# Latent attention begins after half of its keys; weight parts are handed on block by block

### What is the reference?

```python
def _dsa_mixer(h, w_in, kv_norm, w_uk, w_uv, w_o, rel_bias):
    proj = h @ w_in
    q, ckv, iq, ik, iw = jnp.split(proj, A_SPLITS, axis=-1)
    ckv = _rms_norm(ckv, kv_norm)
    ...
        score = jnp.einsum('bhqs,bqh->bqs', jax.nn.relu(idx_logits), iwb.astype(jnp.float32))
        _, sel = lax.top_k(score, topk)
        q_lat = jnp.einsum('bqhd,hdr->bqhr', qb, w_uk) * (A_QK_DIM ** -0.5)
        logits = jnp.einsum('bqhr,bqkr->bhqk', q_lat, kv_sel).astype(jnp.float32)
        logits = logits + jnp.transpose(bias, (0, 3, 1, 2))
        p = jax.nn.softmax(logits, axis=-1).astype(h.dtype)
        o_lat = jnp.einsum('bhqk,bqkr->bqhr', p, kv_sel)
        return jnp.einsum('bqhr,hrd->bqhd', o_lat, w_uv)
    ...
def second_block(...):
    mod = jnp.einsum('bd,lde->lbe', jax.nn.silu(c), ada_w) + ada_b[:, None]
    for i in range(DEPTH):
        sh_t, sc_t, g_t, sh_c, sc_c, g_c = [m[:, None] for m in jnp.split(mod[i], 6, axis=-1)]
        h = x * (1.0 + sc_t) + sh_t
        y = _dsa_mixer(...) if i % N_MIXERS == 0 else _diff_mixer(...)
        x = _layer_norm(DN_ALPHA * x + (1.0 + g_t) * y, ln_g[i, 0], ln_b[i, 0])
        h = x * (1.0 + sc_c) + sh_c
        y = _sqrelu_mlp(h, mlp_w1[i], mlp_w2[i])
        x = _layer_norm(DN_ALPHA * x + (1.0 + g_c) * y, ln_g[i, 1], ln_b[i, 1])
```

### What was edited?

Three things change. The parts of the weights are formed, counted and given back by blocks and not by halves of a unit (the helpers `half_used` and `halves_at` become `block_used` and `blocks_at`; the places that call them move one level in). Latent attention starts its quads after its first half of keys; both tiles of values and the second half of the keys are made in the first quads, the second query product follows the turned key weights, and the ring's place of the key weights is given back at their last transpose. Slabs of `ada_w` move: in the first two layers behind the product that follows each level, and in differential attention from quads 4 to 6 to quads 6 to 9; some fills take the other PSUM buffer.

```diff
-            def half_used(ins, *names):
-
-                ins.then_inc(S("half_used"), 1)
-                value = bump("half_used")
+            def block_used(ins, *names):
+
+                ins.then_inc(S("block_used"), 1)
+                value = bump("block_used")
                 for name in names:
-                    finished(name, (S("half_used"), value))
+                    finished(name, (S("block_used"), value))

             def finished(name, event):
                 done[name] = event
-                halves_at[name] = count.get("half_used", 0), count.get("w_used", 0)
+                blocks_at[name] = count.get("block_used", 0), count.get("w_used", 0)
...
                     if lv in ADA_LEVELS:
-                        ada(2)
+                        ada_close()
                     elif lv == 3:
                         ada_close(in_lin=True)
                     c, first, k0 = parts[lv]
                     linear_part(f"f{L}{c}", w, first, HALF, hT, k0)
+                    if lv in ADA_LEVELS:
+                        ada(2, close=False)
...
-            for n in range(2):
-                linear_feat(f"s0q{n}", w, n * HALF, hT)
-
+            linear_feat("s0q0", w, 0, hT)
             slot = take((slice(0, HALF), I["a_w_uk_2"][0].rearrange("h d r -> (h d) r").rearrange(
                 "(k p) r -> p k r", p=P)))
             uk = slot.rearrange("p a b -> p (a b)").rearrange("p (k r) -> p k r", k=KT)
...
                 ps = open_tmp(f"s0wuk{r}").rearrange("p a b -> p (a b)")
                 for k in range(KT):
                     mm = pe.transpose(ps[:, k * P:(k + 1) * P], uk[:, k, r * P:(r + 1) * P], ident[:])
-                close_tmp(mm, f"s0wuk{r}")
-            wait_read("s0ckvT")
-            slot = take((0, "wuv"), (1, "wuv"))
-            uv = slot.rearrange("p a b -> p (a b)").rearrange("p (r n) -> p r n", r=2)
-            for i in range(NT):
-                ps = open_lin(f"s0v{i}")
-                for c in range(2):
-                    for r in range(2):
-                        mm = pe.matmul(ps[:, c, :], ckvT[:, r, i * P:(i + 1) * P], uv[:, r, c * HALF:(c + 1) * HALF],
-                                       start=(r == 0), stop=(r == 1))
-                if i == 0:
-                    mm.then_inc(S("s0v0_full"), 1)
-                    finished("s0v0", (S("s0v0_full"), 1))
+                if r == 0:
+                    close_tmp(mm, f"s0wuk{r}")
                 else:
-                    finished("s0v1", used(mm))
-            wait_read("s0wuk0", "s0wuk1")
-            for h in range(2):
+                    finished(f"s0wuk{r}", used(mm))
+            linear_feat("s0q1", w, HALF, hT)
+            reserve(HALF, (slice(0, HALF), win(I["a_w_o_2"][0], 0, HALF, 0)))
+
+            def keys_of(h):
+
                 ps = open_tmp(f"s0k{h}")
                 for c in range(4):
                     for r in range(2):
...
                                        wukT[:, r, (4 * h + c) * P:(4 * h + c + 1) * P], ckvT[:, r, :],
                                        start=(r == 0), stop=(r == 1))
                 close_tmp(mm, f"s0k{h}")
-            wait_read("s0q0", "s0q1", "s0k0", "s0k1", "s0v0", "s0v1")
+
+            wait_read("s0ckvT", "s0wuk0", "s0wuk1")
+            keys_of(0)
+            uv = []
+
+            def values_of(i):
+
+                def part(half):
+                    if i == 0:
+                        slot = take((0, "wuv"), (1, "wuv"))
+                        uv.append(slot.rearrange("p a b -> p (a b)").rearrange("p (r n) -> p r n", r=2))
+                    ps = open_lin(f"s0v{i}", 1 - half if i else half)
+                    for c in range(2):
+                        for r in range(2):
+                            mm = pe.matmul(ps[:, c, :], ckvT[:, r, i * P:(i + 1) * P], uv[0][:, r, c * HALF:(c + 1) * HALF],
+                                           start=(r == 0), stop=(r == 1))
+                    if i == 0:
+                        mm.then_inc(S("s0v0_full"), 1)
+                        finished("s0v0", (S("s0v0_full"), 1))
+                    else:
+                        finished("s0v1", used(mm))
+                return part
+
+            wait_read("s0q0", "s0q1", "s0k0")
             heads = (lambda t: lambda g, j, a: t[a * HD:(a + 1) * HD, 2 * g + j, :])

             def stage_first(n):
...
                     stage(number, SLAB_PLACES[place] if place < 3 else [levelmask[:].rearrange("p l t -> p (l t)")[
                         :, 0:HALF], at(6, HALF), at(6.5, HALF), at(7, HALF)], done[free])

-            reserve(HALF, (slice(0, HALF), win(I["a_w_o_2"][0], 0, HALF, 0)))
             attention("s0", quads_16, heads(qT), heads(kT),
                       lambda b, head: vv[:, b, head * HD:(head + 1) * HD], HD, QUAD, (Pq_second, pT_second),
-                      {10: [lambda half: output_turned("s0", 0)]}, lag=2,
-                      after={n: (lambda n=n: (ada(2), stage_first(n))) for n in ADA_QUADS})
+                      {0: [values_of(0)], 1: [values_of(1)],
+                       3: [lambda half: wait_read("s0v0", "s0v1", "s0k1")], 10: [lambda half: output_turned("s0", 0)]},
+                      lag=2, after={0: lambda: keys_of(1),
+                                    **{n: (lambda n=n: (ada(2), stage_first(n))) for n in ADA_QUADS}})
...
             def keys(half):
-                feat_units("s2k1", open_lin("s2k1", half), w, D + HALF, hT)
+                feat_units("s2k1", open_lin("s2k1", 1 - half), w, D + HALF, hT)
...
-                      after={4: lambda: (reserve(HALF, (slice(0, HALF), win(I["b_w_o_2"][0], 0, HALF, 0))), ada(4)),
-                             5: lambda: ada(2), 6: lambda: ada(2)})
+                      after={6: lambda: (reserve(HALF, (slice(0, HALF), win(I["b_w_o_2"][0], 0, HALF, 0))), ada(2)),
+                             7: lambda: ada(2), 8: lambda: ada(2), 9: lambda: ada(2)})
...
             def lows(end, plain):

-                for n in range(formed[0], min(end, len(halves))):
+                for b in range(formed[0], min(end, 2 * len(halves))):
+                    n, k = divmod(b, 2)
                     u, h, width = halves[n]
                     if stuck(u, plain):

                         return
-                    pool.wait_ge(S("high_formed"), n + 1)
-                    for cut in (slice(0, 1), slice(1, 2)):
-                        source = ring[:, u % RING, 2 * h:2 * h + 2, 0:width]
-                        pool.tensor_tensor(wlo[:, n % PARTS, cut, 0:width], source[:, cut, :],
-                                           whi[:, n % PARTS, cut, 0:width].bitcast(F32), ALU.subtract
-                                           ).then_inc(S("low_formed"), 1)
-                    formed[0] = n + 1
+                    pool.wait_ge(S("high_formed"), b + 1)
+                    pool.tensor_tensor(wlo[:, n % PARTS, k:k + 1, 0:width], ring[:, u % RING, 2 * h + k:2 * h + k + 1, 0:width],
+                                       whi[:, n % PARTS, k:k + 1, 0:width].bitcast(F32), ALU.subtract
+                                       ).then_inc(S("low_formed"), 1)
+                    formed[0] = b + 1
...
             def high_parts(end, plain):

-                for n in range(formed[0], min(end, len(halves))):
+                for b in range(formed[0], min(end, 2 * len(halves))):
+                    n, k = divmod(b, 2)
                     u, h, width = halves[n]
                     if stuck(u, plain):

...
                     act.wait_ge(S(f"w_landed{u % RING}{h}"), units[u]["landed"])
                     if n >= PARTS:

-                        act.wait_ge(S("half_used"), n - PARTS + 1)
-                    act.copy(whi[:, n % PARTS, :, 0:width], ring[:, u % RING, 2 * h:2 * h + 2, 0:width]
+                        act.wait_ge(S("block_used"), b - 2 * PARTS + 1)
+                    act.copy(whi[:, n % PARTS, k:k + 1, 0:width], ring[:, u % RING, 2 * h + k:2 * h + k + 1, 0:width]
                              ).then_inc(S("high_formed"), 1)
-                    formed[0] = n + 1
+                    formed[0] = b + 1

             def ahead(name, more=0):

-                high_parts(halves_at[name][0] + PARTS + more, halves_at[name][1])
+                high_parts(blocks_at[name][0] + 2 * (PARTS + more), blocks_at[name][1])
...
-            for n in range(2):
+
+            def queries_read(n):
                 ps = full_lin(f"s0q{n}")
                 read(act.mul(flat(qT[:, 4 * n:4 * n + 4, :]), flat(ps), HD ** -0.5), f"s0q{n}")
+
+            def values_read(i):
+                ps = full_lin_of(act, f"s0v{i}")
+                read(act.copy(vv[:, i, :], flat(ps)), f"s0v{i}")
+
+            def keys_read(h):
+                ps = full_tmp_of(act, f"s0k{h}")
+                read(act.copy(flat(kT[:, 4 * h:4 * h + 4, :]), flat(ps)), f"s0k{h}")
+
+            queries_read(0)
             for r in range(2):
                 ps = full_tmp(f"s0wuk{r}")
```

(63 more changed lines are left out.)

### Where does the old version spend its time?

The page is one execution under the profiler, slowest core; times in us unless marked ns, Lnnn a source line. Parts: engine busy times, 40 slices in busy tenths (PEclk is TensorE's granted clock), DMA queues, the critical chain, the costliest instruction groups (busy, mean ns, idle before and its releaser), DMA issues.

```text
span 1144.5 us, 16781 instructions
## 1 busy us (share of the span) xinstructions
PE 1070.6 (94%) x6634; PEld 900.7 (79%) x6634; DVE 485.5 (42%) x747; ACT 549.8 (48%) x771; POOL 832.7 (73%) x685
## 2 busy tenths in 40 slices
PE   5899999999799999998899999999999699999996
PEld 5778878787588787796678888996887379989994
DVE  5646444246654443474745222006524645230015
ACT  4643557456335574544634443443445335444442
POOL 5997766879776668671057998887786157999995
PEclk9999999999899999999999999999999899999999
DMA  7647633555377336854765767964666824565750
GB/s 249 201 137 288 228 122 116 181 182 166 105 263 233 117 120 165 308 161 138 294 215 172 237 220 276 338 193 147 206 227 229 312 84 134 176 195 184 225 161 38
DMA packets 112804, 221.65 MB, mean 194 GB/s; under 512 B 14944, under 2 KB 21462, under 8 KB 112726
## 3 DMA queue, kind: packets, MB, share of 16 engines
q1 hardware_dynamic: 107552, 210.30, 55.5%
q10 hardware_dynamic: 5174, 10.28, 2.5%
HBM read 219.48 MB, written 1.07 MB: 193 GB/s over the span
## 4 chain that ended last, share of the span: by engine, by line
PE 71%; POOL 9%; DVE 9%; ACT 4%; issue 3%; DMA 2%; ACTq 0%; DVEq 0%; SPq 0%; POOLq 0%
PE lin_ps L358 12%; PE lin_ps L360 11%; PE lin_ps L359 11%; POOL wlo L1024 9%; PE tmp_ps L365 5%; PE tmp_ps L367 5%; PE tmp_ps L366 5%; PE tmp_ps L552 3%; PE tmp_ps L653 3%; PE lin_ps L365 3%; PE lin_ps L367 3%; PE lin_ps L366 3%; ACT whi L1142 2%; PE tmp_ps L422 2%; PE lin_ps L589 1%
## 5 line engine op out<-in xcount | busy, mean ns | idle before, releaser
L1024 POOL TENSOR_TENSOR wlo<-ring,whi 128x512 fp32r<-128x512 f32 (+2 forms) x608 | 795.0, 1338 | 256.6 <-ACT whi L1142 246.8
L1142 ACT CAST whi<-ring 128x1024 fp32r<-128x1024 f32 (+2 forms) x304 | 312.6, 1034 | 412.0 <-PE lin_ps L360 224.8
L358 PE MATMUL lin_ps<-whi,hThi 128*128 128x512 f32 (+2 forms) x528 | 208.5, 395 | 13.7 <-POOL wlo L1024 8.3
L359 PE MATMUL lin_ps<-wlo,hThi 128*128 128x512 f32 (+2 forms) x528 | 201.9, 382 | 0.0
L360 PE MATMUL lin_ps<-whi,hTlo 128*128 128x512 f32 (+2 forms) x528 | 201.6, 382 | 0.0
L365 PE MATMUL tmp_ps<-hThi,whi 128*128 128x256 f32 x520 | 147.5, 284 | 0.1
L367 PE MATMUL tmp_ps<-hThi,wlo 128*128 128x256 f32 x520 | 147.1, 283 | 0.0
L366 PE MATMUL tmp_ps<-hTlo,whi 128*128 128x256 f32 x520 | 147.1, 283 | 0.0
L358 PEld LDWEIGHTS lin_ps<-whi,hThi 128*128 128x128 f32 x528 | 99.9, 189 | 48.4 <-POOL wlo L1024 15.0
L360 PEld LDWEIGHTS lin_ps<-whi,hTlo 128*128 128x128 f32 x528 | 100.0, 189 | 19.7
L1938 DVE TENSOR_TENSOR arena<-tmp_ps,arena 128x1024 f32<-128x1024 f32 x16 | 19.6, 1224 | 222.4 <-ACT arena L1369 222.4
(11 more groups left out here) (288 smaller groups left out, 1471.4 us busy)
## 6 DMA issues: line engine op xcount, KB each, us to landing
ring<-in_mlp_w SPq DMA_DIRECT2D x128, 512.0 KB, 4.4
ring<-in_ada_w SPq DMA_DIRECT2D x82, 512.0 KB, 4.8
ring<-in_w_in SPq DMA_DIRECT2D x80, 512.0 KB, 4.8
ring<-in_b_w_in SPq DMA_DIRECT2D x24, 512.0 KB, 4.5
ring<-in_w_out SPq DMA_DIRECT2D x16, 512.0 KB, 3.4
arena<-in_ada_w SPq DMA_DIRECT2D x27, 256.0 KB, 5.4
ring<-in_a_w_in SPq DMA_DIRECT2D x12, 512.0 KB, 7.4
ring<-in_w_up_hgrn SPq DMA_DIRECT2D x8, 512.0 KB, 3.5
```

The costliest lines, as they stand in the source:

```text
L358: pe.matmul(ps, xh, hi, start=first, stop=False, skip_group_check=True)
L359: pe.matmul(ps, xh, lo, start=False, stop=False, skip_group_check=True)
L1024: pool.tensor_tensor(wlo[:, n % PARTS, cut, 0:width], source[:, cut, :], whi[:, n % PARTS, cut, 0:width].bitcast(F32), ALU.subtract).then_ ...
L1142: act.copy(whi[:, n % PARTS, :, 0:width], ring[:, u % RING, 2 * h:2 * h + 2, 0:width]).then_inc(S("high_formed"), 1)
```

### How long did it take before?

| | us |
|---|---|
| median of three runs | 1145.76 (1145.59 to 1150.3) |
| the profiled execution | 1146.26, span 1144.5 |
| TensorE busy | 1070.6 (94%) |
| GpSimd busy | 832.7 (73%) |
| ScalarE busy | 549.8 (48%) |
| VectorE busy | 485.5 (42%) |
| first scores of latent attention begin | 536.62 |
| TensorE's granted clock, mean | 0.988 of full speed |

### What happened to the run time?

New time over old: 0.9882, so faster.

The changed kernel took 1132.64 us (median of four runs, 1132.25 to 1135.24) against 1145.67 for the kernel before, measured beside it. The ratio is 0.9882, 95% interval 0.9853 to 0.9912: faster by 13 us.

What follows compares the result with a forecast made beforehand. The prediction took TensorE to set the pace, but softmax on VectorE and ScalarE from latent attention's first scores. Its terms: 1145.8 - 7 - 3 - 1 = 1134.8, about 1135 us, range 1126 to 1145.

Steps and rivals of the forecast that it cites:

- Latent attention's early start: Latent attention's start: 10.5 us of products move behind the first scores into TensorE's idle time, taken as a 7 us gain.
- the claim that the slab transfers would start sooner: Latent attention's start: the key weights' place comes back sooner, so slab transfers should start sooner, not hold attention up; no separate size.
- Slabs of differential attention moved to quads 6 to 9: Later attention, TensorE busy 6.80 of 10 us from 900 us: slabs moved from quads 4 to 6 win 3 us.
- Weight parts handed on by blocks instead of halves: Each run of GpSimd: its first wait is halved, but TensorE waits little for it, so 1 us won.
- The way to a slower kernel: Casts and low parts: 0.05 us more for each of 608, half exposed, costs 15 us; kernel ends near 1150 us.

### Why was the prediction right in its time and not in its sum?

The time was forecast as 1135 us, 1126 to 1145, and came out at 1132.64, with the gain from other places than the prediction named. The number was right by luck: 7 of its 11 us were to come from a step that cost time, and a step without a term and one put at 1 us made up for them.

The 13 us came mainly from two parts, about equal in size. With the slabs of `ada_w` alone put back ahead of the products of the first two layers, the kernel took 5.7 us more; and the weight parts handed on by blocks, with the small edits around that, won 5.6 us when they were put alone into the kernel before. Slabs moved to later in differential attention added 4.4, and latent attention's early start took away 2.8. These are differences of medians, but for the 5.6, which is by the ratio; by ratios the other three are 4.1, 3.6 and 3.8.

- **Slabs of `ada_w` put behind the product of each level in the first two layers: no term in the prediction.** In the kernel before, TensorE at level 2 of the second layer stood idle 5.51 us, ended by VectorE, since the PSUM buffer that the slabs needed was to be read by an operation that stood behind 4.6 us of other level work in VectorE's order; the granted clock was 0.56 behind that wait, and sixteen slab matmuls took 3.64 us, against 1.92 in the changed kernel. With the slabs behind the product the wait is gone. With the slabs alone put back ahead of the product, a wait of 6.6 us stood there again, the second layer took 227.1 us for 219.3, and the kernel 1138.36 for 1132.64. In the first layer the same move won nothing that can be seen (238.4 us, and 237.2 with it undone). The wait stood in the trace of before as the longest single one in TensorE's list after the start-up wait of 10.0 us; the prediction looked at the part where the diff is longest instead.
- **Latent attention's early start: forecast as a gain of 7 us, in fact a loss of 3.6 us in its stage.** The prediction moved 10.5 us of products behind the first scores, into TensorE's idle time. The first half of the step held: scores began sooner, 61.8 us after the start of the stage for 72.3 with the old order. What failed is that this lead would last, and the claim that the slab transfers would start sooner. The queue of transfers is in order, and its head waits for the last product that reads the latent keys. Spread between scores, that product ended at 531.6 us instead of 527.3 (73.9 us after the stage's start instead of 70.9), and TensorE then waited 3.21 + 1.57 us for slabs; behind these waits its clock was 0.77 and 0.55 of full speed in two stretches of 5 us, 1.00 in both with the old start. With the old start put back alone the kernel took 1129.84 us, the stage 135.7 for 139.3. With scores 8.1 us later but the transfers where they were, it took 1132.75 us, and the stage was as long as before that edit (139.1 for 139.3). How the 3.6 us divide between late slabs and lost clock is not shown.
- **Slabs of differential attention moved to quads 6 to 9: forecast 3 us, measured 3.2 in the stage.** With them put back the stage took 151.7 us for 148.5, and the kernel 1137.00; four traces that do not differ in this stage's slabs or casts spread from 147.0 to 148.7. The rest of the stage's gain of 7.3 us came with the blocks and the keys' other PSUM buffer: with these and the lead alone it took 152.1 us for 155.8.
- **Weight parts handed on by blocks instead of halves: forecast 1 us, mis-sized.** Blocks with the rest of the small edits won 5.6 us on their own (1139.12 us, ratio 0.9951). In the changed order, casting by halves again cost 12.0 us (1144.60 us). The prediction counted only the waits of TensorE for GpSimd; a cast by halves also comes before whatever stands behind it in ScalarE's order, and the waits can then carry VectorE's name (4.1 us for `modc`, at latent attention's start, with the granted clock 0.92 around it against 1.00). That this is the whole way of the 6.2 us lost there is argued from the trace, not shown.
- **The way to a slower kernel, 0.05 us more for each of 608 parts and half of it exposed, did not come about.** GpSimd's mean went from 1338 to 1349 ns, 0.011 us. ScalarE did pay more than the 0.05: its casts took 46 us more in sum, 0.075 us for each of 608, but it has time to spare. They carry a fixed part: by form, 619 ns for 512 elements and 1048 for 1024 give 0.84 ns an element and 190 ns fixed. The Trainium skill, page "ScalarE: Activation LUTs", What ACT_TABLE_LOAD costs, gives 186 ns and 0.833 ns an element for an ACTIVATE with immediate scale and bias; these casts agree with both.
- **A term missing on the other side:** the first layer is 3.0 us longer, and 1.7 to 4.4 us in every kernel with the other edits, with casts by halves too. ScalarE's first exponential comes 3.3 us later there (30.2 for 26.8 us). In the changed kernel it stands right behind casts of the longer lead, but in five of the other six kernels it waits some 2 to 3 us for VectorE, so the casts ahead of it are not the cause in those. VectorE's own small operations often took longer there: four of 128x8 elements 0.63 us before, 1.72 in the changed kernel and 3.85 with blocks, lead and buffers alone; yet with casts by halves they took 0.63 again, and the layer was as long as any (239.8). The mean granted clock of the stage is 1.00 before and 0.99 in all the others. The lead was not run alone, and the cause stays open.

By stages of the two traces, from before to after: +3.0, -9.4, +2.6, -1.1, -7.3 and -1.0 us make -13.2, the difference of the spans.

### What carries over to other kernels?

Go through the longest single waits of the bounding engine over the whole trace and ask of each edit in the diff whether it touches one, before pricing the edit that has the most lines. An earlier start is worth only as much as everything that the stage still needs comes earlier too: for every buffer that a transfer waits for, find the last reader in the new order, since work spread between other work ends later than work done in one piece. Where two engines share two buffers in turn, put work that needs neither of them between an operation that fills one and the next that needs it back.

### What was not expected of the hardware?

- TensorE idle for 5.5 us had the clock at 0.76 and then 0.56 of full speed in the two 5 us stretches around it, so a wait cost 1.7 us more in the sixteen matmuls behind it (3.64 for 1.92). The same is seen after, where TensorE was busy 1.75 us of 540 to 545 and was granted 0.55 in the next 5 us.
- In the changed order the same work handed on in another size, 608 casts for 304, moved the kernel by 12 us with ScalarE only 53% busy.
- The stages that an edit did not touch repeat to some 0.2 us between traces (192.0 to 192.1 us for the first MLP in six kernels with casts by blocks), so a stage's length can tell apart what medians with intervals of 3 us do not. It cannot everywhere: layer 1 has 237.1 to 239.8 us, and differential attention 147.0 and 147.2 us with a mean granted clock of 0.99 in the stage, but 148.5 and 148.7 with 0.98, in four traces that do not differ in its slabs or casts.
- In the second layer of the kernel before, VectorE's two-input operations of one shape (128x512) took 1.75 to 1.78 us in four of five cases while GpSimd subtracted (0.72 in the fifth), and 0.68 in the one behind it.
